# A streaming encoder step: the load of the constants placed behind the third tile of rows

## The edit

The issue of `consts` stands in the queue behind the loads of the row tiles 0, 1 and 2, where it stood behind that of tile 0. Nothing else differs.

```diff
             load_x(0)
-            sp.dma_start(consts[:], consts_d).then_inc(ld_c, 16)
             load_x(1)
             load_x(2)
+            sp.dma_start(consts[:], consts_d).then_inc(ld_c, 16)
             load_x(3)
             load_x(4)
             load_x(5)
```

## The computation

```python
mod = jax.nn.silu(c) @ w_ada + b_ada
shift, scale, gate = jnp.split(mod, 3, axis=-1)
h = (_layer_norm(x) * (1.0 + scale[:, None, :].astype(jnp.float32))
     + shift[:, None, :].astype(jnp.float32)).astype(x.dtype)
proj = h @ w_in
```

## Where the time went without the edit

| | |
|---|---|
| median of 3 runs | 434.38 us (432.81 to 434.64) |
| profiled execution | 433.77 us, span 431.9 us, mean granted TensorE clock 0.995 |
| busy PE / DVE / ACT / POOL | 417.3 / 265.4 / 128.4 / 130.0 us |
| chain that ended last | PE 88%, DVE 4%, DMA 3%, ACT 2% |
| loads | 41.71 MB read from HBM, 6.36 MB written |

### Its profile

One profiled execution on the slowest core, in us unless ns is written; L12 is line 12 of the kernel. 1 busy time (PEld: TensorE's weight loads), 2 busy tenths in 40 slices (PEclk: granted clock), 3 DMA queues, 4 the chain that ended last, 5 costly groups with the idle time before them and its releaser, 6 DMA issues.

```text
span 431.9 us, 6718 instructions
## 1 busy us (share of the span) xinstructions
PE 417.3 (97%) x2601; PEld 367.1 (85%) x2601; DVE 265.4 (61%) x531; ACT 128.4 (30%) x314; POOL 130.0 (30%) x103
## 2 busy tenths in 40 slices
PE   8799999999999999999999999999999999999993
PEld 3467888989999999889999998999978888888883
DVE  6646683111137766737756555684694888888875
ACT  2846632221110003434345153352481000000000
POOL 1367732201223220293242222421003333333300
PEclk9999999999999999999999999999999999999997
DMA  7999600608512301202200210101582222222241
GB/s 285 425 413 413 265 2 0 244 7 243 186 50 71 110 19 51 54 8 51 54 2 8 54 50 6 51 10 48 126 265 102 71 98 84 86 83 83 82 145 51
DMA packets 24071, 48.14 MB, mean 111 GB/s; under 512 B 11364, under 2 KB 14884, under 8 KB 22728
## 3 DMA queue, kind: packets, MB, share of 16 engines
q1 hardware_dynamic: 24040, 47.72, 32.2%
HBM read 41.71 MB, written 6.36 MB: 111 GB/s over the span
## 4 chain that ended last, share of the span: by engine, by line
PE 88%; DVE 4%; DMA 3%; ACT 2%; issue 1%; SPq 1%; POOL 1%; DVEq 0%; POOLq 0%; ACTq 0%
PE proj_ps L729 15%; PE proj_ps L730 15%; PE proj_ps L731 15%; PE proj_ps L859 8%; PE proj_ps L860 8%; PE proj_ps L861 8%; DMA wada<-w_ada 3%; PE s_ps L765 3%; PE s_ps L593 2%; PE s_ps L788 2%; PE proj_ps L719 2%; PE proj_ps L687 1%; PE proj_ps L674 1%; DVE wo_lo L1348 1%; PE proj_ps L675 1%
## 5 line engine op out<-in xcount | busy, mean ns | idle before, releaser
L729 PE MATMUL proj_ps<-h_hi,w_hi 128*128 128x384 f32 x384 | 133.4, 347 | 0.0
L731 PE MATMUL proj_ps<-h_hi,w_lo 128*128 128x384 f32 x384 | 129.1, 336 | 0.0
L730 PE MATMUL proj_ps<-h_lo,w_hi 128*128 128x384 f32 x384 | 129.1, 336 | 0.0
L1467 POOL TENSOR_TENSOR w_lo<-w_raw,w_hi 128x1024 fp32r<-128x1024 f32 x16 | 41.1, 2571 | 137.1 <-ACT w_hi L997 137.0
L729 PEld LDWEIGHTS proj_ps<-h_hi,w_hi 128*128 128x128 f32 x384 | 72.3, 188 | 2.9 <-issue 1.1
L730 PEld LDWEIGHTS proj_ps<-h_lo,w_hi 128*128 128x128 f32 x384 | 72.3, 188 | 0.8
L731 PEld LDWEIGHTS proj_ps<-h_hi,w_lo 128*128 128x128 f32 x384 | 72.2, 188 | 0.0
L859 PE MATMUL proj_ps<-wo_hi,m_hi 128*128 128x512 f32 (+1 forms) x152 | 58.7, 386 | 0.8 <-DVE mixed L1245 0.8
L860 PE MATMUL proj_ps<-wo_lo,m_hi 128*128 128x512 f32 (+1 forms) x152 | 58.4, 384 | 0.0
L861 PE MATMUL proj_ps<-wo_hi,m_lo 128*128 128x512 f32 (+1 forms) x152 | 58.4, 384 | 0.0
L1240 DVE SCALAR_TENSOR_TENSOR mixed<-th,proj_ps 128x384 f32<-128x384 f32 x24 | 13.3, 553 | 56.2 <-ACT th L1011 56.2
(11 more groups left out here) (189 smaller groups left out, 595.8 us busy)
## 6 DMA issues: line engine op xcount, KB each, us to landing
w_raw<-w_in SPq DMA_DIRECT2D x18, 512.0 KB, 5.6
wada<-w_ada SPq DMA_DIRECT2D x8, 1024.0 KB, 19.6
xs<-x_all SPq DMA_DIRECT2D x9, 512.0 KB, 8.5
xf<-x_all SPq DMA_DIRECT2D x9, 512.0 KB, 4.0
wada_late<-w_ada SPq DMA_DIRECT2D x2, 2048.0 KB, 9.2
y_out<-yr SPq DMA_DIRECT2D x8, 512.0 KB, 2.9
wo_raw<-w_out SPq DMA_DIRECT2D x4, 512.0 KB, 3.2
wo_rest<-w_out SPq DMA_DIRECT2D x4, 512.0 KB, 8.8
```

The lines of the kernel that those rows point to most:

```text
L729: pe.matmul(bank[:, 0:CW], w_hi[:, w, k, :], hi, start=(k == 0), stop=False)
L730: pe.matmul(bank[:, 0:CW], w_hi[:, w, k, :], lo, start=False, stop=False)
L731: mm = pe.matmul(bank[:, 0:CW], w_lo[:, w, k, :], hi, start=False, stop=(k == KT - 1))
L1467: pool.tensor_tensor(w_lo[:, b % 2], w_raw[:, b % RAW], w_hi[:, b % 2].bitcast(F32), ALU.subtract).then_inc(wlo_done, 1)
```

## On the chip

New time over old: 1.0085, so slower.

| | before | after |
|---|---|---|
| median | 433.85 us (5 runs, 432.81 to 434.64) | 437.31 us (5 runs, 436.73 to 437.89) |
| ratio | 1 | 1.0085, 95% interval 1.0071 to 1.0098 |
| span of the profiled execution | 431.9 us | 435.3 us |
| mean granted TensorE clock | 0.995 | 0.986 |

The kernel became 0.85% slower, 3.46 us. Which stretch it comes from is read where TensorE starts the unbroken run of products that fills the rest of the kernel, line 729. The timelines of TensorE give that start, first of the kernel before, then of the one after.

The account below looks back on a forecast made before the run. TensorE bounds the kernel overall, VectorE and ScalarE the first 20 us. A 4.65 us later tanh less the 0.85 us wait gives 3.8 us; less 0.3 us given back, +3.5 us: 437.9 us, between 436.2 and 440.0 us.

Parts of the forecast that it names:

- The delay of the rows: VectorE's and ScalarE's work from the second tile's statistics on, claimed 3.8 us later and reaching TensorE nearly whole.
- the landing of the constants: Start of the kernel: constants behind the same bytes as the third tile, so expected at about its 9.0 us landing.
- ScalarE's tanh of the constants: ScalarE's first step, waiting for the constants: expected at about 9.0 us instead of 4.35 us, 4.65 us later.
- the vanished wait for the second tile: Wait ahead of the second tile's statistics: 0.85 us, claimed to go away, leaving 3.8 us of delay.
- TensorE's clock: TensorE nearly idle from 12 to about 16 us: its speed on restarting left open, the loss could be more.
- nearly without a gap: VectorE and ScalarE up to the first product operand at 21.81 us: claimed almost no idle time, 0.27 us before it.
- What is given back: Beside the longer chain through ScalarE: TensorE's vanished waits give back little, 0.3 us taken off in all.
- TensorE's two waits for modulation weights: TensorE's waits for those weights, 1.3 us in all, claimed to go away but give back little.
- The way in which the kernel would not have become slower: DMA: shared engines land the constants by about 6 us, leaving 0.8 us, 435.2 us; chance of the same time 0.11.

## Afterwards

### Why the prediction was right, and where its terms were off

The main cause of the 3.46 us is the one foretold: the late constants held the statistics of the rows back, by 3.00 us from the second tile on. VectorE works its program in order, and the step that makes the left operand of the modulation product from the constants (cpad) stood ahead of the statistics of the rows. With the constants behind the third tile that step waited until 8.58 us (4.64 us before), with the first two row tiles landed since 3.9 and 5.2 us. Shown by moving that one step behind the statistics of the fourth tile: with the constants as late as in the change, the kernel took 432.5 us, 0.9973 (0.9962 to 0.9985) times the time before, where the change alone took 437.3 us, 1.0085 times. The same move in the kernel before gave 433.5 us, 0.9997 (0.9988 to 1.0006), so it is no gain in itself.

The time foretold was 437.9 us, 3.5 us above the 434.38 us then known; measured were 437.31 us, 3.46 us above 433.85 us. That the sum is closer than its terms is luck: a delay of the rows taken 0.8 us too large and a half clock priced at nothing nearly cancel. In the profiled executions the long run of products that fills the rest of the kernel started 3.44 us later (64.86 to 68.30 us). That is made up of:

- *The delay of the rows: foretold 3.8 us, measured 3.00 us.* The step that failed is the landing of the constants, taken as 9.0 us because the third tile had landed then. But without the constants ahead of it that tile landed at 7.9 us, and the constants at 8.3 us. ScalarE's tanh of the constants moved by 3.94 us instead of 4.65 us, and the vanished wait for the second tile (0.85 us) was taken off rightly: the second statistics moved from 7.73 to 10.73 us.
- *TensorE's clock: named as an open question, priced at nothing, measured 0.76 us at ScalarE's first copy of a transpose (14.44 us before, 18.20 us after).* The prediction took VectorE and ScalarE to run on nearly without a gap; but ScalarE waits there for TensorE's transposes, 1.07 us before and 1.84 us after. From 11.6 to 16.4 us TensorE had only two short groups of transposes, 0.30 and 0.47 us long; the granted clock fell to 0.50 (1.2 GHz) at about 13.7 us and came back in the stretch from 20 to 21 us (0.73 there, 1.00 behind it). The transposes that ScalarE waits for started at 16.41 us, at the lower clock. Twelve products of zeros instead of eight kept the clock at 1.00, and the distance from the second statistics to that copy was 6.70 us instead of 7.47 us (6.71 us before the change). Taken away in the kernel before, with five products of zeros, the clock cost the same 0.77 us there, and 1.0017 (1.0007 to 1.0027) in time.
- *What is given back: foretold 0.3 us, measured 0.32 us.* It was foretold for TensorE's two waits for modulation weights ahead of 19 us, which do go away. They give back little, as foretold, but not because the rows' chain was clearly the longer: in the kernel before the chain that ended last ran through those weights. From the copy to the first product operand, where they lie, the delay shrinks only from 3.76 to 3.66 us. To the long run of products it shrinks to 3.44 us; about 0.2 us of that is a third wait for modulation weights, at 31 us (that group of 16 products took 2.11 us before and 1.92 us after). So the size fits in part by luck.

The sum is 3.00 + 0.76 - 0.32 = 3.44 us.

The Trainium skill, TensorE: Matmul & The Clock Gate, section "Part 1: The HAM clock gate", says that the slow state is the default and that activity lifts it. The traces agree: the clock was 0.50 behind the near-idle stretch, came back at about 20.5 us with TensorE busy since 16.4 us, and was 1.00 where zero products filled the stretch.

The way in which the kernel would not have become slower, a small load that shares the 16 DMA engines with the tiles and lands by about 6 us, did not come about: the constants landed 0.4 us behind the tile ahead of them. The Trainium skill, DMA: Bandwidth & Descriptors, section "Queues, rings and completion order", has each engine take the descriptors of one queue in ring order, though completion need not be in order; the landings here (3.9, 5.2, 7.9 and 8.3 us for three tiles and the constants) agree with the order.

What stays open is the clock's share of the time. The change with twelve zero products was 1.16 us faster than the change alone, of which an estimate from the traces gives the clock about half a microsecond (0.77 us at the copy, 0.37 us at the long run of products where the clock alone was taken away); the constants also landed 1.0 us earlier in its profiled execution, and how the rest of its runs landed is not known. The five runs of the change alone had mean granted clocks from 0.986 to 0.993, and the one at 0.993 was no faster (437.31 us) than one at 0.986 (437.27 us).

### What to carry to other kernels

A load's place in the queue is judged by the instruction that waits for it, and by what stands behind that instruction in its engine's program: here a step of 0.24 us, its result not needed until about 15 us, held back the statistics of six tiles. Ask first whether that step can move; then the load may come late, and even gain (432.5 us). And when rows come later, look at what TensorE does meanwhile: here a filler sized for the old arrival ended too early, and the first work behind the gap ran at half the clock (0.50).

### What the runs showed that was not expected

- The order of two loads changed more than their bytes. With the 121.5 KB of constants behind the first tile the second tile landed at 7.6 to 7.7 us in three traces, and with them behind the third tile at 5.2 to 5.4 us in three, about 2.4 us earlier, where 121.5 KB at the 420 GB/s of the later stretches are 0.3 us (an estimate). With the step on the constants moved out of the way this order also gave the modulation weights 0.72 us earlier. Why the constants cost the tiles behind them so much was not tried.
- The same order of loads landed the constants at 8.3 us in two profiled executions and at 7.3 us in a third, so a landing read from one trace carries about 1 us of doubt here.
- The clock column is not to be read ahead of its first change. It shows 1.00 from the start, yet in the kernel before the weight loads of the zero products follow each other 0.86 us apart up to 7.3 us and 0.43 us apart from 7.94 us on.
